# The opening of a fused two-block kernel in two halves of features, and S5's steps two weight blocks later

**Trace summary.** One profiled execution on the slowest core, in us unless ns is written; L12 is line 12 of the kernel. 1 busy time (PEld: TensorE's weight loads), 2 busy tenths in 40 slices (PEclk: granted clock), 3 DMA queues, 4 the chain that ended last, 5 costly groups with the idle time before them and its releaser, 6 DMA issues.

```text
span 1576.6 us, 18787 instructions
## 1 busy us (share of the span) xinstructions
PE 1555.4 (99%) x7406; PEld 1260.4 (80%) x7406; DVE 751.9 (48%) x1295; ACT 628.1 (40%) x1135; POOL 681.7 (43%) x520
## 2 busy tenths in 40 slices
PE   9999999999999999999999999999999999999998
PEld 6888867788888888888888887568878888888886
DVE  6999524646666352133307698863432420022103
ACT  3534563543435333233332434673442542234322
POOL 1575333244554544454454454024413544444442
PEclk7999999999999999999999999999999999999999
DMA  8676532278534353333333442003213333333331
GB/s 319 138 110 155 134 101 80 55 234 277 197 107 135 114 168 125 100 94 94 107 108 99 136 120 81 14 28 94 81 40 94 104 97 97 103 90 98 96 105 67
DMA packets 223296, 181.08 MB, mean 115 GB/s; under 512 B 24284, under 2 KB 185948, under 8 KB 223080
## 3 DMA queue, kind: packets, MB, share of 16 engines
q1 hardware_dynamic: 214080, 166.68, 36.7%
q10 hardware_dynamic: 9128, 13.19, 2.5%
HBM read 173.28 MB, written 6.56 MB: 114 GB/s over the span
## 4 chain that ended last, share of the span: by engine, by line
PE 80%; ACT 1%; DVE 1%; POOL 0%; issue 0%; DVEq 0%; ACTq 0%
PE banks L649 13%; PE banks L650 13%; PE banks L655 13%; PE banks L731 9%; PE banks L732 9%; PE banks L736 9%; PE banks L778 3%; PE banks L761 1%; PE banks L762 1%; PE banks L763 1%; PE banks L1097 1%; PE banks L1110 1%; PE banks L1197 1%; PE banks L985 1%; PE banks L1183 0%; PE banks L1184 0%
## 5 line engine op out<-in xcount | busy, mean ns | idle before, releaser
L2570 POOL TENSOR_TENSOR w_lo<-raw,w_hi 128x512 fp32r<-128x512 f32 (+1 forms) x484 | 646.4, 1359 | 788.4 <-ACT w_hi L1267 787.5
L1267 ACT ACTIVATE w_hi<-raw 128x512 fp32r<-128x512 f32 (+1 forms) x484 | 275.9, 619 | 324.2 <-PE banks L736 244.4
L649 PE MATMUL banks<-h_hi,w_hi 128*128 128x512 f32 x936 | 367.2, 392 | 0.0
L650 PE MATMUL banks<-h_lo,w_hi 128*128 128x512 f32 x936 | 364.3, 389 | 0.0
L655 PE MATMUL banks<-h_hi,w_lo 128*128 128x512 f32 x936 | 250.2, 389 | 0.0
L649 PEld LDWEIGHTS banks<-h_hi,w_hi 128*128 128x128 f32 x936 | 175.7, 188 | 38.3 <-issue 1.7
L650 PEld LDWEIGHTS banks<-h_lo,w_hi 128*128 128x128 f32 x936 | 175.8, 188 | 36.6 <-issue 0.7
L655 PEld LDWEIGHTS banks<-h_hi,w_lo 128*128 128x128 f32 x936 | 175.7, 188 | 36.6
L2388 DVE SCALAR_TENSOR_TENSOR banks<-att_area,cols,banks 128x512 f32<-128x512 f32 x116 | 87.5, 754 | 3.4
L731 PE MATMUL banks<-w_hi,u_hi 128*128 128x512 f32 x224 | 87.1, 389 | 0.0
L732 PE MATMUL banks<-w_hi,u_lo 128*128 128x512 f32 x224 | 87.1, 389 | 0.0
(11 more groups left out here) (458 smaller groups left out, 2593.4 us busy)
## 6 DMA issues: line engine op xcount, KB each, us to landing
raw<-in_w_in SPq DMA_DIRECT2D x57, 512.0 KB, 4.3
raw<-in_w_ffn_up SPq DMA_DIRECT2D x44, 512.0 KB, 3.9
raw<-in_w_up SPq DMA_DIRECT2D x32, 512.0 KB, 4.0
raw<-in_w_down SPq DMA_DIRECT2D x32, 512.0 KB, 3.7
ada_ring<-in_w_ada SPq DMA_DIRECT2D x24, 512.0 KB, 5.7
raw<-in_w_ffn_down SPq DMA_DIRECT2D x20, 512.0 KB, 3.7
raw<-in_w_s_glu SPq DMA_DIRECT2D x16, 256.0 KB, 3.1
raw<-in_w_mlstm_down SPq DMA_DIRECT2D x8, 512.0 KB, 7.0
```

What stands on the lines that cost most here:

```text
L649: te.matmul(ps, wv[0][:, i, :], rh, start=(i == 0), stop=False)
L650: te.matmul(ps, wv[0][:, i, :], rl, start=False, stop=False)
L1267: sc.activation(W_HI[SLOT[key]][:, part_], raw[:, RAW_SLOT[key], part_], ACT.Copy).then_inc(*hi_set.up((key, n_)))
L2570: gp_.tensor_tensor(W_LO[s_][:, part_], raw[:, RAW_SLOT[key], part_], W_HI[s_][:, part_].bitcast(F32), ALU.subtract).then_inc(*lo_made.up( ...
```

**Old kernel.**

| | us |
|---|---|
| median of three runs (1578.58 to 1580.55) | 1578.58 |
| the profiled execution | 1578.71 |
| its span | 1576.6 |
| PE busy | 1555.4 (99%) |
| DVE, ACT, POOL busy | 751.9, 628.1, 681.7 |

**Task.**

```python
c_act = jax.nn.silu(c)
mod = c_act @ w_ada[l] + b_ada[l]                 # 6 x 1024 values
sh1, sc1, g1, sh2, sc2, g2 = jnp.split(mod, 6)
h = _standardize(x) * (1.0 + sc1) + sh1           # 512 x 1024
proj = h @ w_in + b_in
xm, om, ip, fp, us, ga, gb = jnp.split(proj, ...)
# xm -> convolution -> q, k;  xm -> v;  ip, fp: gates;  om: output gate
# us (512 wide) -> S5 state space model -> gelu -> w_s5_glu
# y = sigmoid(ga) * y_a + sigmoid(gb) * y_b;  y @ w_mix_out
```

**Change tried.** The opening goes through the features in two halves. SP loads the 512 low features of shift and scale together (eight DMAs of 512 KB), then the first two weight blocks of us, then the 512 high features. A block of us is now 256 rows of w_in by all 512 columns, so that all four us tiles are accumulated at once, feature pair by feature pair, in four banks. PE multiplies features 0 to 3, turns the sums of the second half into columns, and multiplies features 4 to 7. DVE takes all eight row tiles of the second half, with h_lo of features 0 to 3 between them. ACT makes h and h_hi of features 0 to 3 without DVE, casts us 2 and 3 before feature 4 and xm 0 before Exp and Sin; us 0 to 2 are emptied in a row. SP's loads of S5's matrices follow the second columns as before.

Behind that, S5's steps on PE move two blocks later (kernel behind xm 6, transposes behind om 0, inputs behind om 2, outputs behind om 7), ACT's and SP's steps with them, and the last four convolution outputs of ACT now stand behind the copy of the gate.

The core of the diff (the rest: places of rows, names of signals, the same order for waits):

```diff
-        ADA_PE = ((1, 3), (1,))
+        ADA_PE = ((1, 3), ())
...
-        feature_blocks("us", w_in, OFF_US, US)
+        for m in range(KD // 2):
+            BLOCKS["us", m] = [(w_in[2 * m * P:2 * (m + 1) * P, OFF_US:OFF_US + US * P].rearrange("(k p) c -> p k c", p=P), 2, US * P)]
...
+        def other_columns(hf):
+
+            pe.wait_ge(*ada_sum[hf])
...
+            def us_high(f):
+                m, i = divmod(f, 2)
+                ((w_hi, _),) = block(("us", m), False)
+                pe.wait_ge(*h1_lo[f])
+                if f < 5:
+                    turn_h1(f + 3)
+                pe.wait_ge(*hi_set[("us", m), i])
+                for b, ps in enumerate(us_banks):
+                    te.matmul(ps[:, :], w_hi[:, i, b * P:(b + 1) * P], h_hi[:, f, :], start=(f == 0), stop=False)
+                    te.matmul(ps[:, :], w_hi[:, i, b * P:(b + 1) * P], h_lo[:, f, :], start=False, stop=False)
...
             first_columns(0)
-            for f in range(4):
+            for f in range(3):
                 turn_h1(f)
+            keep_busy(3)
+            other_columns(0)
             keep_busy(2)
-            other_columns(0)
-            first_columns(1)
-            turn_h1(4)
-            keep_busy(2)
-            other_columns(1)
...
+            for f in range(KD):
+                us_high(f)
+                if f % 2:
+                    us_low(f // 2)
+                if f == 3:
+                    other_columns(1)
...
-            s5_after = {4: [s5_kernel], 6: [lambda: s5_turn(0), lambda: s5_turn(1)], 8: [s5_inputs], 13: [s5_outputs]}
+            s5_after = {6: [s5_kernel], 8: [lambda: s5_turn(0), lambda: s5_turn(1)], 10: [s5_inputs], 15: [s5_outputs]}
...
-            if f % 2 == 0:
+            if f % 2 == 0 or (stage, f) in (("h1", 1), ("h1", 3)):
...
-            act.wait_ge(*mod_set[1])
             for f in range(KD):
+                if f == KD // 2:
+                    high_to(3)
+                if f % 4 == 0:
+                    act.wait_ge(*mod_set["h1", f // 4, 1])
                 modulated("h1", f, mod[:, KD + f:KD + f + 1], mod[:, f:f + 1], h1_sv, h1_dv, h1_hi)
-                if f == 5:
-                    high_to(2)
+            high_to(4)
             act.wait_ge(*s5_dve["pow"])
...
             for m in range(US):
                 high_ahead("us", m)
-                act.wait_ge(*gemm["us", m])
+                act.wait_ge(*gemm["us", KD // 2 - 1])
...
-            s5_after = {1: [s5_pads], 4: [s5_kernel], 6: [lambda: s5_turn(0), lambda: s5_turn(1), s5_tables], 10: [lambda: conv_out(0, 2)], 13: [s5_outputs], 14: [lambda: conv_out(2, 4)], 15: [lambda: conv_out(4, 8)]}
+            s5_after = {3: [s5_pads], 6: [s5_kernel], 8: [lambda: s5_turn(0), lambda: s5_turn(1), s5_tables], 12: [lambda: conv_out(0, 2)], 15: [s5_outputs, lambda: conv_out(2, 4)]}
...
             sc.dma_start(rows[32:32 + H1, 2, :], rows8[H1:2 * H1, :]).then_inc(*moved.up())
+            conv_out(4, 8)
...
+            half_sums(0, ada_dve(0))
+            half_columns(0)
+            half_sums(1, (0,))
+            h1_low(0)
+            h1_low(1)
+            half_sums(1, (1, 2))
+            h1_low(2)
+            h1_low(3)
+            half_sums(1, (3, 4, 5, 6, 7))
+            half_columns(1)
...
-            pool_low_to(INDEX["xm", 7])
+            pool_low_to(INDEX["om", 1])
...
+            ada_half(0)
...
-                if r_ == 0:
-                    sp.wait_ge(*ada_in[-3].all)
-                if r_ == NRAW:
+                if r_ == 2:
+                    ada_half(1)
+                if r_ == NRAW + 1:
                     s5_matrices()
...
-                if key == ("om", 2):
+                if key == ("om", 4):
                     sp.wait_ge(*k_rows_out.all)
...
-                if key == ("gb", 0):
+                if key == ("gb", 1):
                     sp.wait_ge(*y5_out.all)
...
-                if key == ("gb", 1):
+                if key == ("gb", 2):
```

More of the change, by code:

```diff
@@ L506, in build @@
         x_in = [signal(f"x{i}_in", 1, 16) for i in range(2)]
-        ada_in = [signal(f"ada{i}_in", 1, 16) for i in range(len(ada_place))]
+        ada_in = [signal(f"ada{i}_in", 2, 16) for i in range(len(ada_place))]
         ring_in = [signal(f"ada_ring{i}_in", ADA_ORDER[i::NADA], 16) for i in range(NADA)]
@@ L693, in feature_pair @@
                         last.then_inc(*gemm.up(key))
[L695 to L715, removed]
         def token(key, kt, hi, lo, ready, free, banks=(0, 1, 2, 3), between=None):
@@ L814, in keep_busy @@
                 for _ in range(n):
-                    te.matmul(bank[7][:, :], ones[:, :], scr[:, 2, :], start=True, stop=True)
+                    te.matmul(bank[3][:, :], ones[:, :], scr[:, 2, :], start=True, stop=True)
             pe.wait_ge(*ones_set.all)
@@ L825, in turn_h1, with us_low @@
                 transpose(("h1", f), [xn1[:, t, f * P:(f + 1) * P] for t in range(TT)], h1_lo[f])
+            def us_high(f):
[8 more added lines that the diff above has]
+                    te.matmul(ps[:, :], w_hi[:, i, b * P:(b + 1) * P], h_lo[:, f, :], start=False, stop=False)
+            def us_low(m):
+                ((_, w_lo),) = block(("us", m), False)
+                for i in range(2):
+                    pe.wait_ge(*lo_made[("us", m), i])
+                    for b, ps in enumerate(us_banks):
+                        last = te.matmul(ps[:, :], w_lo[:, i, b * P:(b + 1) * P], h_hi[:, 2 * m + i, :], start=False, stop=(2 * m + i == KD - 1))
+                last.then_inc(*gemm.up(("us", m)))
             first_columns(0)
-            for f in range(4):
+            for f in range(3):
                 turn_h1(f)
+            keep_busy(3)
+            other_columns(0)
             keep_busy(2)
-            other_columns(0)
-            first_columns(1)
-            turn_h1(4)
-            keep_busy(2)
-            other_columns(1)
-            turn_h1(5)
-            turn_h1(6)
-            turn["misc"] = 4
-            turn_h1(7)
+            us_banks = [take("acc", ("us", b), us_out[b]) for b in range(US)]
+            for f in range(KD):
[4 more added lines that the diff above has]
+                    other_columns(1)
+            freed[7] = mod_set["h1", 1, 1]
             ring["misc"], turn["misc"] = [4, 5, 6, 7], 3
             h1_ready = [h1_lo[i] for i in range(KD)]
-            feature_pair_high([("us", 0), ("us", 1)], h_hi, h_lo, h1_ready, [us_out[0], us_out[1]])
             pe.wait_ge(*s5_in.all)
@@ L845, in tensor @@
                 transpose(("c5", i), [c_nat[i][:, J, :, :].rearrange("p a b -> p (a b)") for J in range(4)], c_turned[2 * i + 1])
-            for m in range(2, US):
-                feature(("us", m), h_hi, h_lo, h1_ready, us_out[m])
             def s5_kernel():
@@ L1388, in scalar @@
                 else:
[L1389 removed]
+                    sv = scr[:, (m + 2) % NSCR, :]
                     high_ahead("om", m)
```

61 lines of the change are left out of this document (33 added, 28 removed).

**Predicted.** The prediction took PE to bound the kernel, busy 1555.4 of 1576.6 us. Its terms, -1.2 + 6 + 5 = +9.8 on the profiled 1578.71, gave 1588.5 us, in a range of 1578 to 1596.

**Effect.** Slower: a run takes 0.75% more time than it did.

The changed kernel takes 1591.53 us (median of four, 1587.49 to 1593.74) against 1578.96 for the kernel before (1578.58 to 1580.55): a ratio of 1.0075 with the 95% interval 1.0052 to 1.0097, 12.6 us slower. The forecast was 1588.5, in a range of 1578 to 1596. The profiled execution took 1593.74 (span 1591.6), 15.0 more than the one of before.

A forecast was written before the change was run, and what follows sets the result against it.

The forecast's parts named there:

- A: Opening, up to the start of xm0: xm0 starts at 62.3 instead of 63.54, -1.2 us (bounds -3.6 to +1.5).
- rival 3: Break at the half and waits in B bring PE's clock to 0.50, 3.6 us each time; 1592 to 1596, chance 0.13.
- B: xm1 to xm7: POOL without lead beside DVE's long products, and late xm5 weights, make PE wait; +6 us (0 to 9).
- E: The end of S5's last state outputs on PE, 164.33 us in the kernel before; later times are counted from it.
- the 46.7 worked out by that rule: Opening: end of DVE's second-half sums if every POOL half delayed DVE in full, 5.1 us lost; the forecast took 44.0.
- C: Gate to gb1: PE's value transposes wait for ACT, held in order behind gb1's weights; +5 us (2.7 to 6.6).
- Rival 1: POOL keeps up in xm1 to xm7 because DVE's long products start after 72; 1578 to 1582.5 us, chance 0.12.
- Rival 2: Opening: second half of us follows the first without a break, xm0 near 56, 7.5 sooner; 1575 us, chance 0.07.

The follow-up runs named there:

- e1: The changed kernel with ACT's cast of gb1's weights moved from ahead of the gate's copy to behind the first four value copies; 1587.7 us.
- e7: The changed kernel with ACT's order behind the gate rewritten: value copies first, gb1's cast between them, then convolution outputs, then Gelu; 1590.2 us.
- e10: e9 with S5's steps one weight block later than in the kernel before, instead of two; 1584.7 us.
- e8: e7 plus S5's matrices loaded behind xm1's weights, xm1 cast ahead of emptying the us banks and xm2 right behind the first bank; 1583.9 us.
- e5: The changed kernel with only the new opening: S5's steps and ACT's convolution outputs stand where the kernel before had them; 1584.8 us.
- e9: e8 with ACT's forget gates ahead of the four Gelu groups instead of behind them; 1586.7 us.
- e2: The changed kernel with S5's matrices loaded behind the weights of xm0 and xm1, and xm1 cast ahead of emptying the us banks; 1586.6 us.
- e3: The changed kernel with the edits of e1 and e2 together; 1584.1 us.
- e11: e8 with S5's steps one weight block later than in the kernel before, instead of two; 1581.1 us.
- e12: e9 with DVE's gate additions ahead of the S5 outputs and its scans ahead of ys_lo; 1578.94 us, ratio 1.0000 to the kernel before.

**Why the prediction was right, point by point.**

**A, forecast -1.2, measured -2.1.** The first multiplication came at 29.64 (30.2), the second columns at 42.66 (44.0), the first multiplication of the second half at 47.48 (48.9), xm0 at 61.45 (62.3). The unknown cost of POOL beside the sums was put at 2.4; it was 7.07 - 5.32 = 1.8 for DVE, and POOL lost 2.8. Two steps went another way. The tables of ACT were done at 59.3, not at 61.0 (0.96 of the 4.3 taken from before was a wait for DVE that did not come again), and us0's emptying waited for PE, not for them. And the break at the half brought PE's clock to 0.50: the first eight multiplications stand 0.43 apart instead of 0.23, 1.6 us lost, so that rival 3 was present at under half its price. (Its reading of the trace of before was not quite right: in 30 to 32 us PE ran idle multiplications, four in 3.62 us from 29.88 on, at 0.50 behind the columns and transposes.) Over the eleven other profiles of kernels with the new opening A runs from -3.4 to +1.1; the bounds, -3.6 to +1.5, hold all of them.

**B, forecast +6, measured +9.3 (9 was the upper end).** The mechanism was the one named: POOL's lead is gone, its halves take 3.53 beside the products (3.45 was taken), xm5's weights come 15.9 us after SP starts on us_rows. What was too small is how late POOL is by xm4: PE could begin xm4's second half of w_lo only at 91.71, 3.8 later than four blocks of 5.44 and the 4.69 that xm0 took up to its own second half would put it, where the prediction had 1.2. DVE's products began at 66.67, not at 69, because Exp and Sin were done 1.7 sooner, and so they caught xm1's second half; and xm0 itself began 0.9 sooner. At xm6's second half PE was 8.4 late against 6.9, of which I took 6, and the remaining 0.9 was lost mostly behind it, about S5's kernel and transposes, for which I had no term. The 9.3 is also the highest of three profiles of the same instructions ahead of E (7.0 and 6.9 in e1 and e7).

A caution on the rows: the idle times add up to 5.5 us (4.0 and 1.5), while the stretch lost 9.3. Two w_lo products with a wait between them stand 3.55 apart, 0.83 more than without, for 0.55 of idle time, because a row's idle time is counted from the end of the multiplication before.

The Trainium skill, "SBUF — State Buffer", section "SBUF: two separate sides", calls the port pair of DVE and POOL an exclusive lock that is held for a whole instruction. The trace agrees: a product of 2048 elements took 2.29 at 93.84, begun while POOL was idle, and 3.37 at 90.43 beside it, 1.08 more, and a POOL half beside the products took 3.53, about as long as one product. So POOL's pace there is one half per product. For the sums of the opening the 46.7 worked out by that rule did not come: they ended at 35.54 + 7.07 = 42.61, with 1.8 lost and not 5.1, since POOL's last halves (to 37.04 + 7.91 = 44.95) ran behind them.

**C, forecast +5, measured +6.9 (6.6 was the upper end).** The order of ACT was right, and its steps within 0.3 each; PE came to the transposes at E + 12.9 (12.8). gb1's weights landed at E + 11.8, not 13.3, and the wait was 4.5, not 6. What was missing in the term is what followed it: the clock went to 0.50, the 16 transposes took 3.67 instead of 1.91 and gb1's first multiplications lost some 0.6, 2.4 in all. That was rival 3's mechanism, in a place where I had not put it. And the term had a second floor that the prediction did not see: with the wait for the values gone, nearly the same time was lost to the gate chain (e7 to e10).

**The sum.** +9.8 forecast, +14.1 at the gates and 12.6 in the medians. All three signs held; B and C were short by 3.3 and 1.9, and 0.9 better came from A. Both B and C came out above their own upper ends. That the profiled time still lies under the top of the range (1593.74 against 1596) is partly luck: the top had A at its worst, +1.5, and A came out at -2.1. Rival 3 is half present, too: 1.6 in A and 2.4 in C were lost at a clock of 0.50, and its 1592 to 1596 holds the profiled execution, though not the median. Rival 1 (POOL keeps up) did not happen, though e8 shows that a little reordering brings it about. Rival 2 fell as argued: DVE's eight sums ended at 42.61, not by 38, and the second columns stood behind the first half's products and waited 0.41 for them.

**What to carry to other kernels.**

When an opening is pulled forward, look for the engine whose lead was made by the old delay: here PE's xm0 came 2 us sooner and POOL's xm1 5 us later (65.72 against 60.61), and the opening alone cost 6.5 behind it (e5). Before pricing a step that is moved across two blocks of the bounding engine, list every chain that starts at the step and the work that is left to cover each; the longest is only the first floor, and e7 shows how the next one takes over in full. And change the order on all engines of a chain, or on none: e9 moved one of two and lost 4 us of part C by it, 2.8 in the medians beside e8.

**What was not expected of the hardware.**

A wait of PE costs more than its row says. In a row of short ones 0.55 of idle time stood for 0.83 from start to start: a multiplication's row here is 0.39 long though the next one starts 0.23 later, so 0.16 of the wait hides in the row before it, and 0.10 goes to the first multiplication behind it (0.33 to the next start).

After the waits of 2.5 and 4.5 us in the changed kernel the granted clock was 0.50 from 47.5 to 50.9 and from 197.7 to 204.5, the lower of the two levels, with 1.6 and 2.4 us lost. This does not follow every such wait. The wait of 3.5 us that all these kernels have between 485 and 500 us has a stretch at 0.50 beside it in the kernel before and in the changed one, and none in e2, e3 and e5, where the clock stayed at 1.00; nor did it fall after the wait of 2.9 in e11. Kernels with long waits in this part also differ more among their executions: 1583 to 1591 for e2, 1577.7 to 1580.2 for e12, which has none left. That the clock behind the waits makes this difference is not shown, for only one execution of each kernel was profiled.
